# Second mixer: one weight matrix for both scan directions inside a chunk, instead of one for each

### What does this kernel compute?

```python
def ssd_chunked(x, dt, a, bm, cm):
    ...
    xd = (x * dt[..., None]).reshape(bsz, nc, c, SSM_GROUPS, SSM_HPG, SSM_HEAD_DIM)
    la = (dt * a).reshape(bsz, nc, c, SSM_GROUPS, SSM_HPG).transpose(0, 3, 4, 1, 2)
    a_cum = jnp.cumsum(la, axis=-1)
    ...
    lmat = jnp.exp(jnp.where(lower, a_cum[..., :, None] - a_cum[..., None, :], -jnp.inf))
    cb = jnp.einsum('bclgn,bcsgn->bgcls', cc, bc)
    y_diag = jnp.einsum('bgjcls,bcsgjp->bclgjp', cb[:, :, None] * lmat, xd)
    ...
    return (y_diag + y_off).reshape(bsz, seq, SSM_GROUPS, SSM_HPG, SSM_HEAD_DIM)

def mamba2_mixer(...):
    ...
    y = (ssd_chunked(xs, dt_fw, a[0], bm, cm)
         + flip(ssd_chunked(flip(xs), flip(dt_bw), a[1], flip(bm), flip(cm)))
         + xs * d_skip.reshape(SSM_GROUPS, SSM_HPG, 1))
```

### What was edited?

The differences of both directions are added up on GpSimd (inside a chunk, one of the two is zero wherever the other isn't), and ScalarE takes the exponential of that one 128x512 matrix. It takes the exponential of `decayed` first, and then waits for the addition. VectorE builds in the other half of `m_EW` the sum of both masked C·B products, each times dt of its direction per key (a partition), as one multiplication and four fused operations of 128x128, each step waiting for the one before; it multiplies this with the exponential. TensorE makes one product with plain x per head and chunk. The products of x with dt on VectorE are gone; those of GpSimd for the states stay.

```diff
@@ TensorE
-            pe.wait_ge(*K.at("m_xdt", (g, 1)))
+            pe.wait_ge(*K.emptied(("mtr", g, 0)))
+            pe.wait_ge(*K.emptied(("mtr", g, 1)))
...
             for k in range(NT):
                 sl = slice(k * P, (k + 1) * P)
-                mm(y[rows, sl], xd[0][:, k, hc], pair[:, 0, sl], start=True, stop=False)
-                m = mm(y[rows, sl], xd[1][:, k, hc], pair[:, 1, sl], start=False, stop=False)
+                mm(y[rows, sl], M["x_tok"][:, k, hc], pair[:, 0, sl], start=True, stop=False)
@@ VectorE
-            ve.wait_ge(*K.emptied(("mtr", g, 1)))
-            if g == 0:
-                ve.wait_ge(*K.emptied(("mt1",)))
-            tt(heads(xd[d][:, :, :]), heads(x_tok[:, :, :]), by_head(dt_tok, d), MUL).then_inc(*K.inc("m_xdt", (g, d)))
 
         def weighted(j):
             n = 4 * g + j
             pair = M["pair"][n % 2]
+            ve.wait_ge(*K.emptied(("mcb", g)))
+            ve.wait_ge(*K.at("m_fall", n))
+            if n == 0:
+                ve.wait_ge(*K.emptied(("mt1",)))
+            col = row[0] + j
+            step(tt(chunked(pair[:, 1, :]), chunked(cbs[0][:, :]), dt_tok[:, :, col:col + 1].to_broadcast([P, NT, P]), MUL))
+            for k in range(NT):
+                sl, col = slice(k * P, (k + 1) * P), row[1] + j
+                m = stt(out=pair[:, 1, sl], in0=cbs[1][:, sl], scalar=dt_tok[:, k, col:col + 1], in1=pair[:, 1, sl],
+                        op0=MUL, op1=ADD)
+            step(m)
             ve.wait_ge(*K.at("m_exp", n))
-            ve.wait_ge(*K.emptied(("mcb", g)))
-            tt(pair[:, 0, :], pair[:, 0, :], cbs[0][:, :], MUL)
-            tt(pair[:, 1, :], pair[:, 1, :], cbs[1][:, :], MUL).then_inc(*K.inc("m_weighted", n))
+            tt(pair[:, 0, :], pair[:, 0, :], pair[:, 1, :], MUL).then_inc(*K.inc("m_weighted", n))
@@ ScalarE
-            m.then_inc(*K.inc("m_fall", n))
+            m.then_inc(*K.inc("m_falls", n))
+            ac.wait_ge(*K.at("m_falls", n))
+            act(ce, ce, ACT.Exp).then_inc(*K.inc("m_decayed_exp", n))
             ac.wait_ge(*K.at("m_fall", n))
-            act(pair, pair, ACT.Exp, scale=-1.0).then_inc(*K.inc("m_exp", n))
-            act(ce, ce, ACT.Exp).then_inc(*K.inc("m_decayed_exp", n))
+            act(pair[:, 0, :], pair[:, 0, :], ACT.Exp, scale=-1.0).then_inc(*K.inc("m_exp", n))
@@ GpSimd
-            ce = M["decayed"][n % 3]
+            ce, pair = M["decayed"][n % 3], M["pair"][n % 2]
+            po.wait_ge(*K.at("m_falls", n))
+            tt(pair[:, 0, :], pair[:, 0, :], pair[:, 1, :], ADD).then_inc(*K.inc("m_fall", n))
             po.wait_ge(*K.at("m_decayed_exp", n))
```

More of the change, by code:

```diff
@@ L1744, in mamba_vector @@
     stt = ve.e.scalar_tensor_tensor
-    acum, tok, H, xd, cbs = (M[n] for n in ("acum", "tok", "H", "xd", "cbs"))
+    acum, tok, H, cbs = (M[n] for n in ("acum", "tok", "H", "cbs"))
     dt_tok = tok[:, 0, :, :]
@@ L1841, in ssd @@
         yield
[L1843 to L1847, removed]
         for d in range(2):
```

### What did one profiled run look like?

How to read it: one execution, slowest core, us unless ns; L and a number is a source line. 1 busy time by engine, 2 the same in 40 slices (tenths; PEclk the granted TensorE clock), 3 DMA queues, 4 the chain that set the end, 5 groups by cost and what they waited for, 6 DMA issues and landing times.

```text
span 3822.9 us, 40474 instructions
## 1 busy us (share of the span) xinstructions
PE 3483.6 (91%) x16578; PEld 2860.3 (75%) x16578; DVE 2324.1 (61%) x3077; ACT 1529.6 (40%) x2073; POOL 491.2 (13%) x203
## 2 busy tenths in 40 slices
PE   6888899997899987999999999999789888899998
PEld 5777678875777776888786777888577777677886
DVE  5777755557677776775675236654549776524334
ACT  5666432224666653222345233222442354423222
POOL 0000000000221210000223330000234111230000
PEclk9999999997999998999999999999899998999999
DMA  3111122222223322333210224332223101322221
GB/s 132 51 54 51 56 77 100 90 89 75 96 80 100 99 83 88 123 131 110 84 47 32 89 88 160 132 121 88 72 77 127 55 22 40 121 88 88 100 91 63
DMA packets 58104, 331.86 MB, mean 87 GB/s; under 512 B 5840, under 2 KB 8064, under 8 KB 23104
## 3 DMA queue, kind: packets, MB, share of 16 engines
q1 hardware_dynamic: 57920, 329.28, 24.1%
HBM read 320.72 MB, written 8.53 MB: 86 GB/s over the span
## 4 chain that ended last, share of the span: by engine, by line
PE 70%; DVE 17%; ACT 10%; issue 2%; DVEq 0%; DMA 0%; POOL 0%; POOLq 0%; SPq 0%; ACTq 0%
PE banks L555 10%; PE banks L556 10%; PE banks L557 10%; PE banks L576 10%; PE banks L578 10%; PE banks L577 10%; DVE c_acc L3190 5%; ACT m_EW L301 2%; ACT w_hi L301 2%; ACT work L301 2%; DVE w_lo L534 1%; ACT L296 1%; DVE work L669 1%; PE banks L907 1%; DVE work L758 1%
## 5 line engine op out<-in xcount | busy, mean ns | idle before, releaser
L576 PE MATMUL banks<-u_hi,w_hi 128*128 128x512 f32 x1664 | 658.8, 396 | 42.9 <-DVE u_lo L617 27.6
L301 ACT ACTIVATE w_hi<-stage 128x2048 fp32r<-128x2048 f32 (+4 forms) x268 | 486.5, 1817 | 484.5 <-PE banks L557 392.4
L577 PE MATMUL banks<-u_lo,w_hi 128*128 128x512 f32 x1664 | 655.0, 394 | 0.0
L578 PE MATMUL banks<-u_hi,w_lo 128*128 128x512 f32 x1664 | 654.2, 393 | 0.0
L534 DVE TENSOR_TENSOR w_lo<-stage,w_hi 128x2048 fp32r<-128x2048 f32 (+1 forms) x183 | 419.4, 2293 | 208.9 <-ACT w_hi L301 208.1
L534 POOL TENSOR_TENSOR w_lo<-stage,w_hi 128x2048 fp32r<-128x2048 f32 (+1 forms) x85 | 344.1, 4050 | 1552.0 <-ACT w_hi L301 1552.0
L555 PE MATMUL banks<-u_hi,w_hi 128*128 128x512 f32 (+1 forms) x1224 | 494.7, 404 | 17.2 <-DVE u_lo L617 11.9
L556 PE MATMUL banks<-u_lo,w_hi 128*128 128x512 f32 (+1 forms) x1224 | 482.5, 394 | 0.0
L557 PE MATMUL banks<-u_hi,w_lo 128*128 128x512 f32 (+1 forms) x1224 | 481.9, 394 | 0.0
L576 PEld LDWEIGHTS banks<-u_hi,w_hi 128*128 128x128 f32 x1664 | 317.0, 191 | 118.7 <-issue 52.8
L578 PEld LDWEIGHTS banks<-u_hi,w_lo 128*128 128x128 f32 x1664 | 316.8, 190 | 67.5
(11 more groups left out here) (392 smaller groups left out, 5751.7 us busy)
## 6 DMA issues: line engine op xcount, KB each, us to landing
stage<-weights SPq DMA_DIRECT2D x244, 1024.0 KB, 4.8
m_decayed<-running_sums SPq DMA_DIRECT2D x32, 512.0 KB, 5.4
ff_mod_w<-mod_weights SPq DMA_DIRECT2D x13, 1024.0 KB, 6.9
ffn_mod_w<-mod_weights SPq DMA_DIRECT2D x11, 1024.0 KB, 6.9
gates<-work SPq DMA_DIRECT2D x8, 512.0 KB, 4.5
stage<-weights SPq DMA_DIRECT2D x4, 768.0 KB, 4.2
stage<-weights SPq DMA_DIRECT2D x8, 384.0 KB, 3.2
stage<-weights SPq DMA_DIRECT2D x9, 256.0 KB, 3.1
```

The lines of the kernel that those rows point to most:

```text
L301: return self.e.activation(out, in_, func, **more)
L576: pe.e.matmul(dst[j], hi, X.hi[:, k, :], start=k == 0, stop=False)
L577: pe.e.matmul(dst[j], hi, X.lo[:, k, :], start=False, stop=False)
L578: m = pe.e.matmul(dst[j], lo, X.hi[:, k, :], start=False, stop=k == w.kt - 1)
```

### How fast was the old version?

| | |
|---|---|
| median of 3 runs | 3828.09 us (3822.56 to 3829.18) |
| profiled execution, its own time | 3824.22 us |
| its span | 3822.9 us, granted clock 0.962 |
| TensorE busy | 3483.6 us (91%) |
| VectorE busy | 2324.1 us (61%) |
| ScalarE busy | 1529.6 us (40%) |
| GpSimd busy | 491.2 us (13%) |
| chain that ended last | PE 70%, DVE 17%, ACT 10% |

### What was expected?

TensorE was taken to set the pace where the change acts, busy 61.38 us of a 65.0 us stretch. The terms summed as 3828 - 28 - 10 + 3 = 3793 us, range 3777 to 3815 us.

### Faster or slower?

Slower: a run takes 0.54% more time than it did.

The changed kernel takes 3846.46 us (median of 4 runs, 3844.15 to 3851.49) against 3825.61 us before: ratio 1.0054, 95% interval 1.0042 to 1.0065, so it is 20.9 us slower. Its profiled execution took 3851.49 us, with a span of 3850.2 us.

The account below looks back on a forecast made before the run.

Parts of the forecast that it names:

- The removed product was worth 28 us: TensorE's queue, within-chunk products: 128 products fewer at 0.22 us each, claimed to save 28 us.
- nearly all on the path that sets the end: TensorE's within-chunk products: nearly all of the 28 us of queue time removed was claimed to shorten the kernel.
- Heads are prepared one ahead, so this is mostly hidden: GpSimd's 32 additions, about 1.4 us each, and ScalarE's wait for them: claimed mostly hidden, charged 3 us.
- VectorE's total stays: VectorE's work in the scan: 31 us of x times dt lost, 32 us of work per head gained.
- The first head's weights come earlier, about 10 us back: Start of each group: weights some 3 us earlier without x times dt, about 10 us of TensorE's idle time back.
- The slower kernel that I named as a rival: ScalarE stands still per addition as VectorE and GpSimd slow each other: some 2 us per head, about 3850 us; chance 0.05.

### Why was the prediction wrong?

**The main cause.** The changed kernel is 20.9 us slower because ScalarE waits for GpSimd's addition in its queue ahead of the silu of z and the squares, for which TensorE's product of the group norm waits. It waits 17.7 us in all, most of it once per group in the second head (2.03 us in a middle group). TensorE's wait ahead of the norm's product thereby grows from 1.43 to 3.06 us in seven of the eight groups, and behind three of these waits the granted clock falls, at the first of them to 0.50. With the addition left out, and with it the wait, the changed kernel took 3817.0 instead of 3846.5 us, 29 us less and below the kernel before. With ScalarE's exponentials moved one step later, behind those two jobs, and everything else of the change kept, the kernel took 3802.5 us, 44 us less. The same move gave 8.7 us in the kernel before and 20 us in the kernel before with one of the two products left out, neither of which has an addition. So about 24 us of the 44 go with the wait for the addition, and the rest is what the better order gives to a kernel with one product.

**The removed product was worth 28 us: wrong here.** The prediction counted 128 products at 0.22 us of TensorE's queue each. The spacing and the count were right. What failed is "nearly all on the path that sets the end". With only this product left out of the kernel before, the time fell from 3827.7 to 3820.2 us. TensorE's idle time ahead of the product grew by 11 us, because VectorE's weights for a group's last heads come no earlier, and the clock over the stretch went from 0.97 to 0.94, some 16 us at full speed over 530 us. A TensorE that was 94% busy did not by itself set the pace: at the start of a group the chain of waits before ran through ScalarE from 1120.4 to 1136.5 us, without a gap in ScalarE's queue.

**"Heads are prepared one ahead, so this is mostly hidden", GpSimd's addition charged with 3 us: the step that turned the sign.** The result of the exponential was indeed needed only later. What stood behind the wait in ScalarE's queue was needed sooner: the silu of z and the squares. In the middle group the exponential ran at 1145.41 us behind 2.03 us of waiting, and the table load for the silu followed only then, at 1146.06 us. In place of the 3 us charged, leaving the addition out gave 29 us. Most of GpSimd's additions took what I had estimated (1.29 us in the median against 1.4 us), but the one for a group's second head, for which ScalarE waits, took 3.01 us, since it met a VectorE instruction.

**"VectorE's total stays", 31 us of work lost and 32 us gained: wrong by 30 us of busy time.** The new operations take 29.7 + 53.8 + 22.1 = 105.6 us. What they replace took 22.4 + 21.9 us for the weights and 30.9 us for x times dt, 75.2 us. Undisturbed, a head's weights take 2.6 us instead of 1.3 us, where I had said 1 us more, and against GpSimd they were seen at 5.7 us (1173.56 to 1179.24 us). This cost less than it seems: with the four fused operations left out the kernel took 3837.4 us, 9 us less and still slower than before, with a lower clock as idle time fell.

**The first head's weights come earlier, about 10 us back: a misreading of where TensorE waited.** The prediction put the 15.2 us of waits for VectorE ahead of a group's first head. In the trace of the kernel before none stands there: they are seven waits of 2.0 to 2.2 us, in the middle groups one each ahead of the last head (at 1113.12 us, for example), while the first head's weights lie ready some 9 us before TensorE uses them. So x times dt, gone from the first head's way, could give nothing back. The idle time at the product rose from 24.4 to 43.6 us, with its waits at a group's last two heads (2.79 and 1.67 us in the group from 1133 us), where the longer work stands behind the convolutions in VectorE's queue.

**The sum, redone for the scan's stretch.** The removed product gives -28 us. TensorE's idle time at the two places adds 66.1 - 35.6 = 30.5 us. The clock takes 0.06 x 552 = 33 us where it took 0.03 x 530 = 16 us, so +17 us. That is +19.5 us, and the stretch grew by 19.2 us. The clock has two digits, so this term is good to some 5 us. The same three terms come within 3 us of the stretch in each of the six other runs. For the changed kernel with the exponentials moved they give -24 us, where the stretch shrank by 24.5 us.

**The slower kernel that I named as a rival was the right mechanism,** ScalarE standing still for each addition while VectorE and GpSimd slow each other, with about 3850 us and a chance of 0.05. That its time came so near is partly luck: it set 2 us for each of 32 heads, 64 us, against a gain of 38 us. The wait came to 17.7 us, most of it in one head of each group, and cost 24 to 29 us, and the gain on the other side was 7.5 us from the product.

### What carries over to other kernels?

Before a wait is called hidden because its result is needed late, read what stands behind it in the same engine's queue: here 17.7 us of waiting in ScalarE's queue cost some 24 to 29 us. A product taken from an engine that is 94% busy is worth its queue time only where the chain of waits runs through that engine. Here 28 us of queue time gave 7.5 us in one order of ScalarE's queue and 15.8 us in another; the rest became idle time, and idle time can lower the clock of what follows. A change that moves work between engines should be timed together with its best place in each queue: the same change measured +20.9 us in one order and, in the other, about 12 us less than the kernel before with the same move.

### What did the runs show of the hardware?

The clock can add to the price of a wait, but not after every one. Of seven TensorE waits of some 3.06 us ahead of the norm's product, three were followed by a lower granted clock, one of them by 0.50 over 4 us. Behind a wait of 3.94 us it was 0.80 and then 0.77. In the kernel before, waits of 1.43 us and five of 2.20 or 2.21 us were followed by 1.00, but one of 2.19 us (before 1385.17 us) by 0.63 over the 4 us stretch. Over the scan's stretch the changed kernel lost some 17 us to the clock beside 30.5 us of added idle time.

A GpSimd addition of 128x512 took 1.26 us alone and 3.01 us when it met a VectorE instruction with two inputs in SBUF, and a VectorE weight split of 2.29 us took 4.48 us when it met a GpSimd multiplication. ScalarE, which waited for that addition, stood still for 2.03 us.
